# Dispatching the rows of a mixture-of-experts layer per expert instead of per group, with half of the experts' weights cast ahead

## The diff under test

Every expert now has 160 fixed places of its own (128 rows and a remainder of 32), and rows past 160 go to up to 31 overflow blocks of 128 rows, whose expert is found at run time. TensorE runs 63 units in a fixed order, 32 fixed ones ("e") and 31 overflow ones ("o"), whether an overflow block holds rows or not; the weights of an overflow unit are fetched by eight indirect DMAs with computed row indices, which are out of bounds for a block that is not used. The unweighted output of each expert is stored to DRAM, and stage E gathers two rows for a token and weights them there. The weights of 15 of the experts (3, 5, ..., 31) are cast from DRAM to DRAM on GpSimd's queue during stage A, and loaded as bf16 by SyncE's queue in stage D; the others are still cast by their loads; the first three are loaded during stage C. The zeroing of the (larger) dispatch buffer moves to stage B. In stage C the attention half of w_out is read as 4 chunks of 128 rows instead of 8 of 64, and the routing is done once for all 16 tiles after the last of them (about 60 dependent VectorE operations on up to 512 elements a partition, and 33 short matmuls), in place of about 16 for each tile and the chain over the tiles. Each token is scattered twice.

```diff
-CAPG = 640
-NSLOT = 4 * CAPG
-OOB = 4096.0
-NCH = CAPG // 128
+CAP = 160
+REM = CAP - 128
+NJ = 128 // REM
+NOV = 31
+SOV = NEXP * CAP
+NSLOT = SOV + NOV * 128
+NWB = 3
+BIGI = 20000.0
+PRECAST = tuple(range(NWB, NEXP, 2))
...
+def expert_units():
+    units = [("e", 0)]
+    for e in range(1, NEXP):
+        units.append(("e", e))
+        units.append(("o", e - 1))
+    return units
+XU = expert_units()
+        ogb = [sb([128, 8, 512], BF16) for _ in range(2)]
+        oub = [sb([128, 8, 512], BF16) for _ in range(2)]
+        odb = [sb([128, 4, D], BF16) for _ in range(2)]
+        xs = [sb([128, 2, D], BF16) for _ in range(3)]
+        xT = [sb([128, 8, CAP], BF16) for _ in range(2)]
+        hid = [sb([128, 4, CAP], BF16) for _ in range(2)]
...
+        def sp_zero_rows(sp, n):
+            nx = NSLOT // 128
+            if n < nx:
+                sp.dma_start(out=XB[n * 128:(n + 1) * 128, :], in_=zx).then_inc(x_zst, 16)
+            else:
+                r0 = SOV + (n - nx) // 2 * 128
+                c0 = (n - nx) % 2 * 512
+                sp.dma_start(out=YB[r0:r0 + 128, c0:c0 + 512], in_=zx.bitcast(F32)).then_inc(x_zst, 16)
...
+                while zdone < nz * (jn + 1) // len(JOBS):
+                    sp_zero_rows(sp, zdone)
+                    zdone += 1
...
-            sp.wait_ge(c_z, 2)
-            for r0 in range(0, NSLOT, 128):
-                sp.dma_start(out=XB[r0:r0 + 128, :], in_=zx).then_inc(c_zst, 16)
-                sp.dma_start(out=WB[r0:r0 + 128, :], in_=zw).then_inc(c_zst, 16)
...
-                    sp.dma_start(out=otl[b2], in_=OTS[:, :, io * 128:(io + 1) * 128].rearrange("h p t -> p h t")).then_inc(c_ld[b2], 16)
+                    sp.dma_start(out=otl[b2], in_=OTS.rearrange("h d t -> (h d) t")[:, io * 128:(io + 1) * 128].rearrange("(c p) t -> p c t", p=128)).then_inc(c_ld[b2], 16)
...
+        def sp_store_fixed(sp, e):
+            u = XU_POS["e", e]
+            b = e % 2
+            sp.wait_ge(d_yA, dn_act(DN0[u + 1]))
+            sp.wait_ge(d_yV, dn_dve(DN0[u + 1]))
+            r0 = e * CAP
+            sp.dma_start(out=YB[r0:r0 + 128, :], in_=ysm[b]).then_inc(ym_st[b], 16)
+            w = D // NJ
+            for j in range(NJ):
+                sp.dma_start(out=YB[r0 + 128:r0 + CAP, j * w:(j + 1) * w], in_=ysr[b][j * REM:(j + 1) * REM, 0:w]).then_inc(ym_st[b], 16)
+        def sp_load_rows(sp, u):
+            kind, k = XU[u]
+            b = u % 3
+            if u >= 3:
+                sp.wait_ge(d_tp, u - 2)
+            if kind == "e":
+                sp.dma_start(out=xs[b][:, 0, :], in_=XB[k * CAP:k * CAP + 128, :]).then_inc(d_xs[b], 16)
+                sp.dma_start(out=xs[b][0:REM, 1, :], in_=XB[k * CAP + 128:(k + 1) * CAP, :]).then_inc(d_xs[b], 16)
+            else:
+                r0 = SOV + k * 128
+                sp.dma_start(out=xs[b][:, 0, :], in_=XB[r0:r0 + 128, :]).then_inc(d_xs[b], 16)
...
+        def sp_load_weights(sp, e):
+            b = e % NWB
+            if e >= NWB:
+                sp.wait_ge(d_dn, DN0[XU_POS["e", e - NWB] + 1])
+            sp.dma_start(out=wgb[b], in_=WGB[e].rearrange("(p c) n -> p c n", c=8)).then_inc(d_wp[b], 16)
+            sp.dma_start(out=wub[b], in_=WUB[e].rearrange("(p c) n -> p c n", c=8)).then_inc(d_wp[b], 16)
+            sp.dma_start(out=wdb[b], in_=WDB[e].rearrange("(c p) n -> p c n", p=128)).then_inc(d_wp[b], 16)
         def sp_stage_d(sp):
...
-                        [(otl[b2][:, h, :], woutA[:, h, cg * 512:(cg + 1) * 512]) for h in range(8)]
+                        [(otl[b2][:, c, :], woutA[:, c, cg * 512:(cg + 1) * 512]) for c in range(4)]
...
+            pe.matmul(pf[5][:, :], lhsT=ltb, rhs=AB.rearrange("p t e -> p (t e)"), start=True, stop=False)
+            ins = None
+            for t in range(NTO - 1):
+                n = NTO - 1 - t
+                ins = pe.matmul(pf[5][:, (t + 1) * 32:512].rearrange("p (t e) -> p t e", e=32), lhsT=onesb,
+                                rhs=AB[:, t:t + 1, :].broadcast_to([128, n, 32]), start=False, stop=(t == NTO - 2))
+            ins.then_inc(c_rk, 1)
...
+        def pe_d_transposes(pe, u):
+            kind, k = XU[u]
+            b = u % 3
+            nstat = sum(2 if XU[q][0] == "e" else 1 for q in range(b, u + 1, 3))
+            pe.wait_ge(d_xs[b], 16 * nstat)
+            if u > 0:
+                pe.wait_ge(d_xTA, u)
+            ins = None
+            for c in range(8):
+                ins = pe.transpose(out=pb[0][:, c * 128:(c + 1) * 128], in_=xs[b][:, 0, c * 128:(c + 1) * 128], identity=identb)
+            if kind == "e":
+                if k > 0:
+                    pe.wait_ge(d_xTV, k)
+                for c in range(8):
+                    ins = pe.transpose(out=pb[1][:, c * REM:(c + 1) * REM], in_=xs[b][0:REM, 1, c * 128:(c + 1) * 128], identity=identb[0:REM, 0:REM])
+            ins.then_inc(d_tp, 1)
...
+        def pe_d_gu(pe, u, half):
+            kind, k = XU[u]
+            s = 2 * u + half
+            if kind == "e":
+                wg, wu, n = wgb[k % NWB], wub[k % NWB], CAP
+            else:
+                wg, wu, n = ogb[k % 2], oub[k % 2], 128
+            if half == 0:
+                if kind == "e":
...
+            for j in range(2):
+                fc = 2 * half + j
+                bank = pf[2 * (s % 2) + j]
+                mm_chain(pe, bank[:, 0:n], [(wg[:, c, fc * 128:(fc + 1) * 128], xT[u % 2][:, c, 0:n]) for c in range(8)])
+                ins = mm_chain(pe, bank[:, 256:256 + n], [(wu[:, c, fc * 128:(fc + 1) * 128], xT[u % 2][:, c, 0:n]) for c in range(8)])
+            ins.then_inc(d_gu, 1)
...
+        def pe_d_dn(pe, u):
+            kind, k = XU[u]
+            wd = wdb[k % NWB] if kind == "e" else odb[k % 2]
+            pe.wait_ge(d_hid, 2 * (u + 1))
+            for cg in range(2):
+                s = DN0[u] + cg
+                pe_dn_free(pe, s)
+                mm_chain(pe, pf[4 + s % 2][:, :], [(hid[u % 2][:, fc, 0:128], wd[:, fc, cg * 512:(cg + 1) * 512]) for fc in range(4)]).then_inc(d_dn, 1)
+        def pe_d_dn_rem(pe, u):
+            kind, k = XU[u]
+            if kind != "e":
+                return
+            s = DN0[u] + 2
+            w = D // NJ
+            pe_dn_free(pe, s)
+            ins = None
+            for fc in range(4):
+                for j in range(NJ):
+                    ins = pe.matmul(pf[4 + s % 2][j * REM:(j + 1) * REM, 0:w], lhsT=hid[u % 2][:, fc, 128:CAP],
+                                    rhs=wdb[k % NWB][:, fc, j * w:(j + 1) * w], start=(fc == 0), stop=(fc == 3))
+            ins.then_inc(d_dn, 1)
+            pe_d_transposes(pe, 0)
+            for u in range(len(XU) + 1):
+                if u < len(XU):
+                    pe_d_gu(pe, u, 0)
+                if u > 0:
+                    pe_d_dn(pe, u - 1)
+                if u < len(XU):
+                    pe_d_gu(pe, u, 1)
+                if u + 1 < len(XU):
+                    pe_d_transposes(pe, u + 1)
+                if u > 0:
+                    pe_d_dn_rem(pe, u - 1)
...
+        def act_d_silu(act, u, half):
+            s = 2 * u + half
+            n = CAP if XU[u][0] == "e" else 128
+            act.wait_ge(d_gu, s + 1)
+            if s >= 2:
+                act.wait_ge(d_hid, s - 1)
+            gu = pfa[:, (s % 2) * 1024:(s % 2) * 1024 + 1024].rearrange("p (j c) -> p j c", j=2)
+            act.activation(out=sgb[s % 2][:, :, 0:n], in_=gu[:, :, 0:n], func=AF.Silu).then_inc(d_sg, 1)
+        def act_d_xT(act, u):
+            act.wait_ge(d_tp, u + 1)
+            if u >= 2:
+                act.wait_ge(d_gu, 2 * (u - 1))
+            act.activation(out=xT[u % 2][:, :, 0:128], in_=pb[0][:, :].rearrange("p (c t) -> p c t", c=8), func=AF.Copy).then_inc(d_xTA, 1)
...
+        def dve_d_hid(dve, u, half):
+            s = 2 * u + half
+            n = CAP if XU[u][0] == "e" else 128
+            dve.wait_ge(d_sg, s + 1)
+            if half == 0 and u >= 2:
+                dve.wait_ge(d_dn, DN0[u - 1])
+            gu = pfa[:, (s % 2) * 1024:(s % 2) * 1024 + 1024].rearrange("p (j c) -> p j c", j=2)
+            dve.tensor_tensor(out=hid[u % 2][:, 2 * half:2 * half + 2, 0:n], in0=sgb[s % 2][:, :, 0:n], in1=gu[:, :, 256:256 + n],
+                              op=ALU.mult).then_inc(d_hid, 1)
...
+                    dve.wait_ge(e_gt[0][b2], 16 * (io // 2 + 1))
+                    dve.scalar_tensor_tensor(out=hl[b2], in0=yg[0][b2], scalar=w1[:, io:io + 1], in1=hl[b2], op0=ALU.mult, op1=ALU.add).then_inc(e_y1, 1)
...
+                if i % 2 == 0 and i // 2 < len(PRECAST):
+                    pool_precast(pool, PRECAST[i // 2])
...
+        def pool_precast(pool, e):
+            pool.dma_start(out=WGB[e].rearrange("(p c) n -> p (c n)", c=4), in_=ewg[e].rearrange("(p c) n -> p (c n)", c=4)).then_inc(pc_st, 16)
+            pool.dma_start(out=WUB[e].rearrange("(p c) n -> p (c n)", c=4), in_=ewu[e].rearrange("(p c) n -> p (c n)", c=4)).then_inc(pc_st, 16)
```

(173 more changed lines are left out.)

509 lines of the change are left out of this document (250 added, 259 removed).

## What the kernel has to compute

```python
u = rmsnorm(h) ; [gla | attention] = split(u @ w_in)
h = h + concat(gla_mixer, dilated_attention) @ w_out
u = rmsnorm(h)
# hierarchical experts, T = 2048 tokens on a core, D = 1024
g_sel   = argmax(u @ wg + bg)                    # top-1 of 4 groups
top_v, top_i = top_k(e_logits[g_sel], 2)         # top-2 of the group's 8 experts
weights = softmax(g_logits)[g_sel] * softmax(top_v)
moe     = sum over the 2 experts: weight * ((silu(u @ w_gate[e]) * (u @ w_up[e])) @ w_down[e])
out     = rmsnorm(h + moe)
```

## Baseline

| of the kernel before | value |
| --- | --- |
| the profiled execution's time, and its span | 3045.4 us, 3043.6 us |
| 0 to 800 us (stage A, most of it): PE busy, granted clock, DMA share | 543.17 us, 0.84, 0.24 |
| 950 to 1450 us (stage B, most of it) | 330.44 us, 0.52, 0.21 |
| 1620 to 1800 us (inside stage C) | 127.00 us, 0.50, 0.18 |
| 1950 to 2860 us (inside stage D) | 803.74 us, 0.94, 0.71 |
| 2860 to 3044 us (the end of D, and E) | 45.34 us, 0.63, 0.49 |
| issue of one indirect DMA on GpSimd, scatter (L1765) and gather (L1797) | 989 ns, 1009 ns |
| PSUM to SBUF copy of transposed rows, 128x1024 bf16, ScalarE L1224 | 1023 ns |
| expert weights, issue to landing: ewg, ewu, ewd | 15.3, 19.6, 9.9 us |
| HBM read, written | 307.62 MB, 60.01 MB |

### Its profile

How to read it: one execution, slowest core, us unless ns; L and a number is a source line. 1 busy time by engine, 2 the same in 40 slices (tenths; PEclk the granted TensorE clock), 3 DMA queues, 4 the chain that set the end, 5 groups by cost and what they waited for, 6 DMA issues and landing times.

```text
span 3043.6 us, 40194 instructions; the slowest of 8 cores (3017.2 to 3043.6 us)
## 1 busy us (share of the span) xinstructions
PE 2095.7 (69%) x12308; PEld 1115.8 (37%) x12308; DVE 1119.7 (37%) x2334; ACT 834.7 (27%) x1699; POOL 627.8 (21%) x803
## 2 busy tenths in 40 slices
PE   1788788775337776665476764699599599869910
PEld 0344444442124444420133333355255255435500
DVE  0224444423434454469022224144244334424433
ACT  1344444453645555420011110111011011011112
POOL 0224434321114443333000003100000000100022
PEclk9779898886555555555555555799799799979965
DMA  9212111110141112310611211877678847747645
GB/s 188 56 42 60 49 48 60 44 46 16 57 117 29 48 51 74 77 42 20 153 52 56 65 42 53 139 119 117 121 111 123 151 70 125 123 96 125 98 170 195
DMA packets 194314, 261.00 MB, mean 86 GB/s; under 512 B 27803, under 2 KB 151835, under 8 KB 194108
## 3 DMA queue, kind: packets, MB, share of 16 engines
q0 software_dynamic: 90048, 121.91, 24.1%
q1 hardware_dynamic: 104060, 136.53, 15.4%
HBM read 307.62 MB, written 60.01 MB: 121 GB/s over the span
## 4 chain that ended last, share of the span: by engine, by line
PE 52%; DVE 11%; issue 10%; DMA 10%; ACT 7%; SPq 5%; POOL 5%; DVEq 1%; ACTq 0%; POOLq 0%
PE pf L474 41%; DMA arena<-WB 3%; DVE arena L1479 2%; DMA arena<-H 2%; POOL arena L1740 2%; DMA arena<-VS 2%; PE pb L849 2%; PE pf L828 2%; PE pf L672 1%; ACT arena L1182 1%; PE pf L810 1%; POOL arena L1671 1%; POOL arena L1715 1%; PE pf L908 1%; SPq L496 1%
## 5 line engine op out<-in xcount | busy, mean ns | idle before, releaser
L474 PE MATMUL pf<-arena 128*128 128x512 bf16 (+5 forms) x7552 | 1433.4, 351 | 150.5 <-ACT arena L1017 66.5
L474 PEld LDWEIGHTS pf<-arena 128*128 128x128 bf16 (+2 forms) x7552 | 679.0, 110 | 869.8 <-issue 406.4
L1233 ACT ACTIVATE arena<-pf 128x512 f32<-128x512 f32 (+1 forms) x256 | 111.9, 437 | 690.8 <-PE pf L474 689.6
L1593 DVE TENSOR_TENSOR arena<-arena,pf 128x512 bf16<-128x512 f32 (+1 forms) x256 | 124.5, 488 | 469.5 <-ACT arena L1233 372.3
L1182 ACT ACTIVATE arena<-pf,arena 128x384 bf16<-128x384 f32 x384 | 201.5, 577 | 132.8 <-PE pf L810 132.8
L1740 POOL TENSOR_TENSOR arena<-arena 128x384 bf16<-128x384 bf16 x192 | 174.7, 910 | 298.7 <-ACT arena L1182 298.5
L828 PE MATMUL pf<-arena 128*65 128x128 bf16 x1152 | 179.9, 307 | 70.2 <-POOL arena L1740 52.5
L1612 DVE SCALAR_TENSOR_TENSOR arena<-pf,arena 128x512 f32<-128x512 f32 x280 | 209.6, 749 | 37.4 <-PE pf L474 32.2
L828 PEld LDWEIGHTS pf<-arena 128*65 128x65 bf16 x1152 | 113.1, 157 | 135.6 <-issue 132.5
L1778 POOL DMA_DIRECT2D arena<-ewd x32 | 24.3, 758 | 668.2 <-PE pf L474 668.2
L810 PE MATMUL pf<-arena 64*128 64x128 bf16 x1152 | 97.3, 301 | 32.9 <-DVE arena L1454 32.9
(11 more groups left out here) (187 smaller groups left out, 2090.2 us busy)
## 6 DMA issues: line engine op xcount, KB each, us to landing
arena<-ewg POOLq DMA_DIRECT2D x32, 1024.0 KB, 15.3
arena<-ewu POOLq DMA_DIRECT2D x32, 1024.0 KB, 19.6
arena<-ewd POOLq DMA_DIRECT2D x32, 1024.0 KB, 9.9
arena<-xw SPq DMA_DIRECT2D x48, 512.0 KB, 4.2
arena<-VS SPq DMA_DIRECT2D x92, 130.0 KB, 3.3
arena<-KS SPq DMA_DIRECT2D x92, 128.0 KB, 3.1
YB<-arena SPq DMA_DIRECT2D x4, 2560.0 KB, 18.1
H<-arena SPq DMA_DIRECT2D x16, 512.0 KB, 2.9
```

Source lines behind the costliest of these rows:

```text
L474: ins = pe.matmul(out, lhsT=l, rhs=r, start=(j == 0), stop=(j == n - 1))
L1233: act.activation(out=sgb[s % 2][:, 0:n1 - n0], in_=pf[2 * (s % 2)][:, 0:n1 - n0], func=AF.Silu).then_inc(d_sg, 1)
L1593: dve.tensor_tensor(out=hid[ex % 2][:, fc, n0:n1], in0=sgb[s % 2][:, 0:n1 - n0], in1=pf[2 * (s % 2) + 1][:, 0:n1 - n0], op=ALU.mult).then_ ...
```

## On the chip

New time over old: 0.9194, so faster.

The changed kernel took 2807.37 us (median of 4 runs, 2801.77 to 2812.66); the ratio to the kernel before is 0.9194, 95% interval 0.9151 to 0.9238, so it is faster by 8.1%.

What follows compares the result with a forecast made beforehand. The prediction took TensorE to bound stage D before, and three queues near their limits after. Its sum was 3058 - 336 (stage D) - 52 (stage C) + 65 (stages E, B, A) = 2735 us, 2600 to 2900 eight times in ten.

Steps and rivals of the forecast that it cites:

- the pair of units at 20 us: Stage D: a fixed and an overflow unit take 20 us, from TensorE 18, DMA 18.5, GpSimd 13, none perfect.
- a stage D of 665 us: Stage D: 32 x 20 us plus 25 for its start, 665 instead of 1001 us, 336 saved.
- its slow case: Stage D: clock at half, a pair 34 us with waits and late overflow loads, kernel about 3180 us; slower 0.05.
- Precasting: Casting weights ahead costs stage A 15 us; with bf16 loads, DMA averages 14.5 us a pair before rows and outputs.
- The forecast's price of a bf16 load: Stage D: a bf16 load of an expert's weights needs about 10 us of DMA, a casting one some 19.
- Stage D's start: Stage D: 25 us for its start, added to 32 pairs of 20 us.
- Stage C: Full-height matmuls save 57 us, an earlier start 20, a longer routing and scatter tail gives 25 back: 52 saved.
- The small terms: Zeroing on the load queue costs stage B 25 us; gathering twice as much costs stage E 25 more.
- The way to the other side: Stage D: clock falls to half with a lower busy share, D 1110 us, kernel about 3180 us; slower 0.05.

## Looking back

### Why the direction was right and the forecast 72 us too low

The forecast was 2735 us, the kernel took 2807. The main cause of the gain is stage D, the experts: 787 us instead of 1002 on the slowest cores. What fell is the number of columns that TensorE has to run, from 61,440 an expert to 18,432 for the fixed and 12,288 for the overflow part. On cores 0 to 3 TensorE ran a fixed and an overflow unit together in 16.0 us where one expert over all the rows of its group took 26.3. The second cause is stage C, projection and routing, 357 us instead of 471.

**The step that failed is the pair of units at 20 us, and with it a stage D of 665 us.** A pair is TensorE's work for the 160 fixed places of one expert and for one overflow block of 128 rows. It was built from three engines: TensorE 18 us, DMA 18.5, GpSimd 13, and a little for imperfection. All three sizes were near: TensorE took 16.0, DMA bound at 19.3 us a pair once the overflow loads were left out, GpSimd's nine indirect issues took some 11.5. The pair took 23.4 to 23.9 because of how they wait for each other, for which the forecast allowed 1.5 us; late overflow loads it named only in its slow case. The weights of an overflow block are fetched by indirect loads even when the block is empty, as all of them are but one on each of two cores. I priced these loads as GpSimd's issue time alone. But they stand in GpSimd's queue behind a casting weight load of 3 MB, and TensorE waits for them: 14 to 15 us every second pair on cores 0 to 3, after which DMA idles 9 us for want of a free buffer. On cores 4 to 7 the wait hardly appears, but TensorE receives its instructions slowly for some 5 us a pair while GpSimd issues the loads, and then runs some 7 us at 1.2 GHz. With the fetches left out and everything else kept, the kernel took 2678.9 us, ratio 0.881 against 0.919, and stage D 642 us on average (771 with them): near the forecast's 665. With the fetches issued but not waited for, stage D took 622 us on cores 0 to 3 and still 793 on cores 4 to 7; so the two costs are separate. Each holds back one half of the cores, and the kernel's time is that of the slowest core, so both would have to go.

**Precasting** was counted as 15 us lost in stage A and a pair cheaper in DMA. Stage A lost 55 us (807 against 753 on the slowest cores), and on cores 0 to 3 the DMA time that it freed went into the idle stretches behind those waits: without precasting DMA was full (1.04 of its time, against 0.75), stage D was as long (771 us on average) and the kernel took 2773.3 us, ratio 0.911, no slower. On cores 4 to 7 leaving out the precasting also ended the slow feeding, though every fetch was still issued. With the overflow loads gone as well the kernel took 2712.8 us, against 2678.9 with precasting; the intervals just overlap, so the part is worth roughly 34 us once DMA is the bound. The forecast's price of a bf16 load, 10 us against 19 for a casting one, had no row behind it and was not measured alone: it makes a pair 4.5 us cheaper, where the two runs without overflow loads show 100 us of stage D, 3.2 us a pair.

**Stage D's start** was counted as 25 us beside 32 pairs; of 787 us, 32 pairs at 23.85 leave 24, as forecast. (There are 31 pairs and one fixed unit alone; by 31, 48 us are left.) The start has a wait of its own: GpSimd stands idle for 37 us before the first fetch, until VectorE has cleared the overflow buffers.

**Stage C** was expected to save 52 us and saved 114, which hid 62 of the 161 us by which stages A and D were missed (40 and 121). The first tile came 27 us earlier and the tail of routing and scatter grew by 15, near the 20 and 25 expected. The saving on the tiles was under-sized at 57 us: it was 103 from the first to the last, some 8 us a tile in the middle, of which full-height matmuls explain 3.8 (16 of 427 ns, 512 columns at 1.2 GHz, for 16 of 449 and 8 of 427). With them the mean granted clock in the stage rose from 0.50 to 0.65, and the routing left the loop. That these two make up the rest is argued, and how they share it was not tried.

**The small terms:** stage B, with the zeroing, grew by 4 us on the slowest cores and by 10 on average over the cores, not by 25. Stage E's second gather cost 27.5, against 25. **The way to the other side** was a clock at half level through the whole of stage D and a total of 3180 us; the clock did fall, from 0.94 in the middle of the stage before to 0.79 on core 6 and 0.84 on core 0 between 1950 and 2600 us, but only in and behind the stretches in which TensorE waited or was fed slowly. With the overflow loads left out it was 0.91 on core 0 from 1950 to 2400 us.

**Luck:** the forecast's total is 2.6% off because stage C and the zeroing came out better than priced (62 and 21 us) while stages D and A cost 161 us more; the nearness of the total is in part luck.

### What to carry to other kernels

A load that moves nothing is not free (here such loads cost the kernel 128 us, 2807 against 2679): it takes its place in the queue, and whoever waits for it waits for all that stands before it. For work of run-time size, look for a way to leave out the wait of an empty block or to put its loads ahead of the bulk ones, rather than only to leave out its bytes. When three engines are each sized just under the new period, work out the waits between them before believing the largest; and when a part is meant to free an engine, check in the trace that this engine is then the one that is waited for.

### What the hardware showed that was not expected

Out-of-bounds indirect loads appear as 4-byte packets of 0.01 us, served beside the other queue's packets of 0.1 to 0.4 us, so that on core 0 those of two blocks' loads drained over some 18 us (2176 to 2194), until the weight load beside them had ended.

The same program behaves differently on the two dies. In both executions of the changed kernel, on different chips, TensorE's waits that end with nothing shown, from 1950 to 2600 us, add up to 108 to 149 us on each of cores 4 to 7, and to 2.4 us or less on cores 0 to 3. Four or five matmuls with their weight loads arrive every 1.4 us in such a stretch. The Trainium skill, "Runtime: NRT & Kernel Launch", section "Instruction fetch mechanics", says that instructions are refilled in blocks of 16 KiB and that this is mostly hidden. The 16,384-byte packets of queue 8 (core 6, one every 10 to 22 us, 0.9 to 1.9 us each) agree with the block size; but the slow stretches come at a fixed place after GpSimd's issue and not at those packets, so this page does not explain them. That they need the empty fetches is shown, since they are gone without them. That the fetches are not enough is shown too: with every fetch issued but no precasting, such waits add up to 0 to 3 us on cores 4 to 7. By what path they come is open, and so is why on one die only.
